# Layer a's input projection with one level of Strassen over pairs of column chunks

**Profiler page.** One profiled execution on the slowest core, in us unless ns is written; L12 is line 12 of the kernel. 1 busy time (PEld: TensorE's weight loads), 2 busy tenths in 40 slices (PEclk: granted clock), 3 DMA queues, 4 the chain that ended last, 5 costly groups with the idle time before them and its releaser, 6 DMA issues. The chain is left out here.

```text
span 1202.8 us, 21633 instructions
## 1 busy us (share of the span) xinstructions
PE 1149.1 (96%) x8190; PEld 753.5 (63%) x8190; DVE 465.9 (39%) x1209; ACT 401.9 (33%) x942; POOL 386.9 (32%) x485
## 2 busy tenths in 40 slices
PE   8999999999899999899999999999998999898998
PEld 4676576577677783345544648565556978696543
DVE  2333333000155651144322301676674455645510
ACT  4111111111266640032211421766564344444300
POOL 0666555000000000048524201554555635352000
PEclk9999999999999999999999999999999999999999
DMA  7333334388111499516667872602004967665901
GB/s 276 140 140 139 139 116 161 147 295 301 49 62 37 162 390 386 197 42 244 244 245 252 319 254 69 206 1 71 2 1 110 258 158 231 191 179 145 276 24 52
DMA packets 87041, 201.85 MB, mean 168 GB/s; under 512 B 9962, under 2 KB 37530, under 8 KB 85786
## 3 DMA queue, kind: packets, MB, share of 16 engines
q1 hardware_dynamic: 86938, 200.47, 49.9%
HBM read 187.65 MB, written 75.37 MB: 219 GB/s over the span
## 5 line engine op out<-in xcount | busy, mean ns | idle before, releaser
L466 PE MATMUL bank<-region,la_hT 128*128 128x512 f32 x640 | 285.0, 601 | 1.0 <-DMA region<-in_a_w_in 1.0
L466 PEld LDWEIGHTS bank<-region,la_hT 128*128 128x128 f32 x640 | 173.3, 275 | 95.1 <-issue 44.2
L1432 PE MATMUL bank<-region,lb_oT 128*128 128x512 f32 (+1 forms) x448 | 187.4, 573 | 0.4 <-DVE lb_oT L268 0.4
L1432 PEld LDWEIGHTS bank<-region,lb_oT 128*128 128x128 f32 x448 | 83.8, 191 | 88.2 <-issue 84.2
L545 POOL TENSOR_TENSOR pa_swapped<-pa_normed,pa_tables 128x256 f32<-128x256 f32 (+1 forms) x60 | 50.1, 855 | 68.9 <-DVE pa_normed L560 68.9
L1792 POOL TENSOR_TENSOR x<-cs_chunks_turned 128x496 f32<-128x496 f32 x32 | 40.0, 1250 | 97.8 <-ACT cs_chunks_turned L1879 54.1
L2243 POOL TENSOR_SCALAR ab_probs<-ab_probs,ab_rec,lb_gates 128x128 f32<-128x128 f32 (+3 forms) x96 | 58.1, 619 | 33.7 <-DVE ab_rec L2289 33.6
L500 ACT ACTIVATE pa_squares<-bank 128x512 f32<-128x512 f32 (+1 forms) x30 | 16.0, 533 | 150.3 <-PE bank L466 142.8
L752 POOL TENSOR_TENSOR la_z<-la_z,aa_rec 128x512 f32<-128x512 f32 x4 | 4.2, 1042 | 184.5 <-DVE aa_rec L767 184.5
L1879 ACT ACTIVATE cs_chunks_turned<-bank 64x512 f32<-64x512 f32 x64 | 37.9, 593 | 62.6 <-PE bank L1733 62.4
L1877 DVE COPY cs_chunks_turned<-bank 64x512 f32<-64x512 f32 x64 | 43.7, 683 | 33.3 <-PE bank L1733 32.5
(11 more groups left out here) (355 smaller groups left out, 2005.7 us busy)
## 6 DMA issues: line engine op xcount, KB each, us to landing
region<-in_a_w_in SPq DMA_DIRECT2D x9, 2048.0 KB, 8.1
out_new_dil_s<-in_cache_dil SPq DMA_DIRECT2D x8, 2032.0 KB, 13.0
region<-in_cache_dil SPq DMA_DIRECT2D x13, 1024.0 KB, 13.8
region<-in_b_w_in SPq DMA_DIRECT2D x6, 2048.0 KB, 8.4
lb_qp<-in_cache_nsa_paged SPq DMA_DIRECT2D x32, 256.0 KB, 5.2
region<-in_cache_nsa_paged SPq DMA_DIRECT2D x32, 256.0 KB, 4.2
sb_sel_keys<-in_cache_nsa_paged SPq DMA_DIRECT2D x64, 128.0 KB, 3.3
sb_sel_values<-in_cache_nsa_paged SPq DMA_DIRECT2D x64, 128.0 KB, 3.9
```

The lines of the kernel that those rows point to most:

```text
L466: ins = nc.tensor.matmul(U[u.v % 3][:, :], permuted(hT[:, k, :], u.g, u.t), W[:, u.c % 2, k, :], start=(k == 0), stop=(k == KC - 1))
L1432: ins = nc.tensor.matmul(U[u.v % 3][:, 0:n], hT[:, k, u.t * P:(u.t + 1) * P], weight_rows(u, k), start=(k == 0), stop=(k == KC - 1))
```

**Old kernel.**

| quantity | value |
|---|---|
| median of 3 runs | 1206.18 us (1204.65 to 1207.6) |
| the profiled execution | 1204.56 us, its span 1202.8 us |
| PE busy over the span | 1149.1 us (96%) |
| DVE, ACT, POOL busy over the span | 465.9, 401.9, 386.9 us |
| stretch 60 to 120 us (q chunks): PE, DVE, ACT, POOL busy | 60.00, 23.49, 9.25, 38.46 of 60.00 us |
| stretch 240 to 300 us (v and z chunks): PE, DVE, ACT, POOL busy | 60.00, 0.00, 9.65, 0.00 of 60.00 us |
| moved by DMA in these two stretches | 140 and 302 GB/s |
| last matmul of the projection ends, next stage's first matmul starts | 323.1 and 324.4 us |

**Reference program.**

```python
def rms_norm(x, g):
    xf = x.astype(jnp.float32)
    y = xf * lax.rsqrt(jnp.mean(xf * xf, axis=-1, keepdims=True) + EPS)
    return (y * g.astype(jnp.float32)).astype(x.dtype)

def project_a(h, w_in, q_gain, k_gain, pos):     # h: (N, T, 1024), w_in: (1024, 5120)
    u = jnp.einsum('ntd,de->nte', h, w_in)
    qkv = u[..., :QKV_A].reshape(N, T, 3, N_GROUPS_A, HEADS_A, HEAD_DIM)
    z = u[..., QKV_A:]
    q = rope(rms_norm(qkv[:, :, 0], q_gain), pos)
    k = rope(rms_norm(qkv[:, :, 1], k_gain), pos)
    return q, k, qkv[:, :, 2], z
```

**Modification.** Two chunks of columns and the two halves of the 1024 rows make four weight blocks B11, B21, B12, B22 of 512x512; two halves of the tokens and of the rows make A11, A12, A21, A22. One level of Strassen's scheme (in Winograd's form) makes the product of a pair of chunks from seven block products instead of eight, each of 8 matmuls of 512 columns. VectorE makes the row sums S1 to S4 once, the weight sums (T1, T2, T4 and one in place of B12, 128x2048 each) in every pair, and adds the products: some are added in PSUM by TensorE itself, some by VectorE from the first product, which ScalarE keeps in SBUF. T1 and T2 lie in the buffer of x, which is loaded again at the end of the stage. The sample's tokens go as before, now with two chunks in one bank. All tokens are in dilated order throughout (tile t holds tokens t, t+4, ...), so the strides are gone from hT and there are 5 tables of rotations for 9. The turns of a pair's last six q or k tiles come in the next pair. The first masks are issued after the last output of values, then the four loads of x.

The diff, cut to its core:

```diff
-        back = TILES * np.arange(P)[:, None] + t - np.arange(SEQ)[None, :]
+        keys = TILES * (np.arange(SEQ) % P) + np.arange(SEQ) // P
+        back = TILES * np.arange(P)[:, None] + t - keys[None, :]
...
+    sp.dma_start(B[:, 0], w[:, 0:HK, 0:WA]).then_inc(S.lasting_sem("pa_b11"), 16)
     x_tile(1)
-    sp.dma_start(W[:, 0, 4:8, :], w[:, 4:8, 0:WA]).then_inc(S.lasting_sem("pa_w0"), 16)
+    sp.dma_start(B[:, 1], w[:, HK:, 0:WA]).then_inc(S.lasting_sem("pa_b21"), 16)
     x_tile(2)
+    sp.dma_start(B[:, 2], w[:, 0:HK, WA:2 * WA]).then_inc(S.lasting_sem("pa_b12"), 16)
     x_tile(3)
     for j in range(4):
         sp.dma_start(S.x[j * NS:(j + 1) * NS, TILES, :], xs).then_inc(S.s_x[TILES], 16)
+    sp.dma_start(B[:, 3], w[:, HK:, WA:2 * WA]).then_inc(S.lasting_sem("pa_b22"), 16)
...
+    ORDER = (("c11", 0), ("c11", 1), ("s", 0), ("c22", 0), ("c22", 1), ("c12", 0), ("c12", 1), ("c21", 0), ("c21", 1))
+    NE = len(ORDER)
     units = []
-    n_qk = n_lin = 0
-    for c in range(10):
-        for t in range(TILES + 1):
+    for p in range(PAIRS_A):
+        for kind, i in ORDER:
             u = Unit()
-            u.c, u.t, u.g, u.v = c, t, (c % 3 if c < 9 else 1), len(units)
-            u.s = t == TILES
-            u.set = rope_set(u)
-            u.R, u.H = P, (HA // 4 if u.s else HA)
+            u.n, u.p, u.kind, u.i = len(units), p, kind, i
+            u.s = kind == "s"
+            u.c = 2 * p + (kind in ("c12", "c22"))
+            u.t = TILES if u.s else i + 2 * (kind in ("c21", "c22"))
+            u.qk = p < 3
...
+        T = S.banks[6:8]
+        B11, B21, B12, B22 = (B[:, i] for i in range(4))
+        T1 = S.x[:, 0:2, :].rearrange("p t (k e) -> p (t k) e", k=2)
+        T2 = S.x[:, 2:4, :].rearrange("p t (k e) -> p (t k) e", k=2)
+        T4 = T1
+        top, bottom = slice(0, SEQ // 2), slice(SEQ // 2, SEQ)
+        A11, A12, A21, A22 = hT[:, 0:HK, top], hT[:, HK:, top], hT[:, 0:HK, bottom], hT[:, HK:, bottom]
+        S1, S2, S3, S4 = A21, rows_sum[:, 0], rows_sum[:, 1], rows_sum[:, 2]
...
+                for p in range(PAIRS_A):
+                    left, right = (slice((2 * p + 2 + e) * WA, (2 * p + 3 + e) * WA) for e in range(2))
+                    more = p + 1 < PAIRS_A
+                    store = store_keys if p < 3 else store_values
+                    at = p * NE
+                    if more:
+                        sp.wait_ge(s_smp, p + 1)
+                        sp.wait_ge(s_t1, p + 1)
+                        sp.dma_start(B11, w[:, 0:HK, left]).then_inc(s_b11, 16)
+                    for e in range(2):
+                        store(at + e)
+                    if more:
+                        sp.wait_ge(s_t4, p + 1)
+                        sp.dma_start(B21, w[:, HK:, left]).then_inc(s_b21, 16)
+                    store(at + 2)
+                    if p < 4:
+                        copy_kept(S, sp, 1, [2 * p, 2 * p + 1])
+                    else:
+                        copy_kept(S, sp, 2, [NB - 2, NB - 1])
+                    if more:
+                        sp.wait_ge(s_p7, 2 * (p + 1))
+                        sp.dma_start(B12, w[:, 0:HK, right]).then_inc(s_b12, 16)
+                    store(at + 3)
+                    store(at + 4)
+                    if more:
+                        sp.wait_ge(s_p3, 2 * (p + 1))
+                        sp.dma_start(B22, w[:, HK:, right]).then_inc(s_b22, 16)
+                    for e in range(5, NE):
+                        store(at + e)
                 a = S.where["prompt_mask"][0]
                 sp.dma_start(first_table[:, :], A["consts"][:, a:a + 6 * P]).then_inc(S.lasting_sem("aa_first_masks"), 16)
                 S.outs += [(s_kout[i], n_kout[i]) for i in range(4)] + [(S.s_vout, S.n_vout)]
+                sp.wait_ge(s_p4, 2 * PAIRS_A)
+                for t in range(TILES):
+                    sp.dma_start(S.x[:, t, :], A["x_prompt"][0, t * P:(t + 1) * P, :]).then_inc(S.s_x_again, 16)
...
+                def product(bank, rows_, weights_, i, first, done):
+                    for k in range(HK):
+                        ins = nc.tensor.matmul(bank[:, :], rows_[:, k, i * P:(i + 1) * P], weights_[:, k, :], start=(first and k == 0),
+                                               stop=(k == HK - 1), skip_group_check=True)
+                    ins.then_inc(done, 1)
...
+                def product_2(p, i):
+                    if i == 0:
+                        pe.wait_ge(s_b21, 16 * (p + 1))
+                    if p == 0:
+                        rows.ready(pe, i, HK)
+                    pe.wait_ge(s_kept, 2 * p + i + 1)
+                    product(S.banks[i], A12, B21, i, False, s_c11)
...
+                def product_5(p, i):
+                    pe.wait_ge(s_t1, p + 1)
+                    if p == 0:
+                        pe.wait_ge(s_s1, 1)
+                    else:
+                        pe.wait_ge(s_c12, 2 * (p - 1) + i + 1)
+                    product(S.banks[4 + i], S1, T1, i, True, s_p5)
+
+                def product_6(p, i):
+                    pe.wait_ge(s_t2, p + 1)
+                    if p == 0:
+                        pe.wait_ge(s_s2, 1)
+                    if i == 0:
+                        wait_used(pe, p, "s", 0)
+                    elif p:
+                        wait_used(pe, p - 1, "c21", 1)
+                    product(S.banks[2 + i], S2, T2, i, True, s_p6)
+
+                def product_7(p, i):
+                    pe.wait_ge(s_t3, p + 1)
+                    if p == 0:
+                        pe.wait_ge(s_s3, 1)
+                    pe.wait_ge(s_u2, 2 * p + i + 1)
+                    product(S.banks[2 + i], S3, B12, i, False, s_p7)
+
+                def product_3(p, i):
+                    if p == 0:
+                        pe.wait_ge(s_s4, 1)
+                    pe.wait_ge(s_c22, 2 * p + i + 1)
+                    product(S.banks[4 + i], S4, B22, i, False, s_p3)
+
+                def product_4(p, i):
+                    pe.wait_ge(s_t4, p + 1)
+                    pe.wait_ge(s_u3, 2 * p + i + 1)
+                    product(S.banks[2 + i], A22, T4, i, False, s_p4)
...
+                for p in range(PAIRS_A):
+                    at = p * NE
+                    behind = 1 <= p <= 3
+                    if behind:
+                        turn(at - 6)
+                        turn(at - 5)
+                    product_1(p, 0)
+                    if p == 0:
+                        turn_x(1)
+                    product_1(p, 1)
+                    if p == 0:
+                        turn_x(2)
+                    if behind:
+                        turn(at - 4)
+                        turn(at - 3)
+                    product_2(p, 0)
+                    if p == 0:
+                        turn_x(3)
+                    product_2(p, 1)
+                    if p == 0:
+                        turn_x(4)
+                    if behind:
+                        turn(at - 2)
+                        turn(at - 1)
+                    sample(p)
+                    product_5(p, 0)
+                    product_5(p, 1)
+                    if p < 3:
+                        turn(at)
+                        turn(at + 1)
+                    product_6(p, 0)
+                    product_6(p, 1)
+                    if p < 3:
+                        turn(at + 2)
+                    product_7(p, 0)
+                    product_7(p, 1)
+                    product_3(p, 0)
+                    product_3(p, 1)
+                    product_4(p, 0)
+                    product_4(p, 1)
...
+                def keep_product_1(p, i):
+                    act.wait_ge(s_p1, 2 * p + i + 1)
+                    if p:
+                        act.wait_ge(s_c21, 2 * (p - 1) + i + 1)
+                    nc.scalar.activation(first_product[:, i, :], S.banks[i][:, :], ACT.Copy).then_inc(s_kept, 1)
...
+                    behind = 1 <= p <= 3
+                    take = square if p < 3 else linear
+                    if behind:
+                        evacuate(at - 6)
+                        evacuate(at - 5)
+                    if p:
+                        (square if p < 4 else linear)(at - 1)
+                    keep_product_1(p, 0)
+                    if p == 0:
+                        x_tile(1)
+                    keep_product_1(p, 1)
...
+                def weight_sum_1(p):
+                    dve.wait_ge(s_b11, 16 * (p + 1))
+                    dve.wait_ge(s_b12, 16 * (p + 1))
+                    if p == 0:
+                        dve.wait_ge(rows.s_turned, 4)
+                        dve.wait_ge(rows.s_ss, 2)
+                    else:
+                        dve.wait_ge(s_p4, 2 * p)
+                    nc.vector.tensor_tensor(T1, B12, B11, ALU.subtract).then_inc(s_t1, 1)
+
+                def weight_sum_2(p):
+                    dve.wait_ge(s_b22, 16 * (p + 1))
+                    dve.wait_ge(s_t1, p + 1)
+                    if p == 0:
```

(191 more changed lines are left out.)

320 lines of the change are left out of this document (168 added, 152 removed).

**After the run.** The kernel now needs 1.4% more time.

The changed kernel takes 1223.8 us (median of 4 runs, 1222.18 to 1224.03), the kernel before 1206.4 us beside it: a ratio of 1.0137, 95% interval 1.0118 to 1.0157, so it is 17 us slower. The profiled execution spans 1222.0 us against 1202.8.

A forecast was written before the change was run, and what follows sets the result against it. The prediction took TensorE to bound the projection. Its terms, -36 + 12 + 8 + 4 = -12 us, gave 1194 us; it predicted 1193 us, range 1181 to 1204.

The forecast's parts named there:

- the waits in the three pairs: Projection, three pairs whose start meets the last six tiles' backlog: 4 us of TensorE waits in each, 12 us together.
- The saving: Projection on TensorE: 40 of 320 large matmuls fewer, 34 us, plus at most 2 us on the sample tiles.
- VectorE busy 40 of 60 us: Pairs with q and k: weight sums (9 us a pair) and adds (some 7 us) fall mostly off TensorE.
- over 4 us: Each q or k tile: 1.45 us for the root and 1.7 us for two swaps on GpSimd alone, over 4 us in all.
- GpSimd "as before": Pairs with q and k: GpSimd's busy time stays as before the change.
- 8 us of waits in pair 0: Pair 0: row sums, tables and three tiles pass one after another through VectorE and GpSimd before product 6, about 8 us.
- 4 us at the end of the stage: Stage end: masks issued behind the last values, with four loads of x before the barrier, cost 4 us.
- The other side that was named: Four pairs with q and k: VectorE-GpSimd lockstep costs 10 us each, not 4, for 1212 us; slower overall had chance 0.05.

**Why the prediction was wrong.**

The kernel took 1223.8 us where 1193 was forecast and 1181 to 1204 given as the range; the direction was wrong too.

**The main cause.** The change made TensorE's work on the projection some 36 us shorter and put it behind VectorE and GpSimd. For each q or k tile these two work in turn (GpSimd's mean square and root, VectorE's norm, GpSimd's swaps), and no tile followed the one before it in less than 5.4 us by the timeline. Before, a tile of matmuls and its turn took 7.4 us. Now the last six tiles of a pair come 3.4 us apart, and the change put VectorE's weight sums (2.28 us each, four a pair) and adds of products between. TensorE, which had waited 1.0 us in this stage, now waited 31.9 us, and the matmuls behind six of these waits took 14.3 us longer, partly at half the clock. Two runs show it from either side, with TensorE's work untouched: with GpSimd's root exchanged for a multiplication the kernel took 1205.5 us, with three quarters of VectorE's weight sums left out 1205.0 us. With both, another order and the late load of x it took 1185.0 us, 21 us below the kernel before. These kernels leave out work that the result needs, so they are no faster kernels to use; they show that TensorE's saving is real and was waited away.

In the terms of the forecast's sum, the waits in the three pairs came out 11 us larger, the halved clock added 14 us for which it had no term, and 4 us came behind this stage: nearly all of the 30 us between its 1194 us and the measured time.

**The saving, 34 us for an eighth fewer large matmuls and at most 2 us on the sample: right.** 40 matmuls at 0.859 us are 34.4 us, and the sample matmuls went from 19.5 to 18.3 us. The pair with v and z, which has no chain of tiles behind it, took 52.0 us for 59.4 us.

**VectorE busy 40 of 60 us, so its work is mostly off TensorE's path: this was the failing step.** The busy times were sized well (38.8 us measured for VectorE, 40.4 for GpSimd, in 69.3 us). But an average says nothing about two engines that wait for each other at each tile: while tiles are due, they pass one in 5.4 us at best, however idle each of them is. In the timeline each tile goes back and forth between them, VectorE idle 1.9 us for the root and 1.4 us for the swaps, GpSimd 0.8 us for the norm. The forecast had seen that the last six tiles of a pair back up into the next one, and counted 4 us of waits a pair for it; measured were 9.4, 8.2 and 5.6 us in pairs 1, 2 and 3, 23 us for 12. The tile was sized too small, "over 4 us" for 5.4. One reason is the mean that I read: the groups on the page mix forms ("+1 forms"), 1450 ns for the root and 855 ns for a swap, while the large tiles alone take 1638 and 976 ns. The other is that I left out the mean square and the norm, which stand in the chain between them.

**GpSimd "as before": wrong in its chain.** Its mean square took 2.94 and 2.24 us in pairs 1 to 3 where a whole weight sum ran on VectorE beside it, against 0.27 to 0.82 us where none did, and the sample tile's fell from 1.9 to 0.5 us on average when the sums were cut to a quarter. The Trainium skill, "GPSIMD Engine Reference", section "Key points", says that GpSimd shares its SBUF interfaces with VectorE and contends with VectorE instructions that have two SBUF inputs; the weight sums are such, and the trace agrees. The one of 2.24 us lies on the way to product 6: at 0.64 us, with the sums cut, that wait of 3.65 us was 1.6 us shorter. The one of 2.94 us cost nothing, for VectorE came to that tile's norm only after its second weight sum. So a part of what the weight sums cost reached TensorE through GpSimd.

**The halved clock: missing from the sum.** The runs of eight matmuls behind waits of 3.2 to 3.7 us took 8.8 to 10.1 us for 7.0, 14.3 us over six of them, with a granted clock of 0.50 to 0.66 in the windows behind. The Trainium skill, "TensorE: Matmul & The Clock Gate", section "What's actually happening", says that the throttled clock is the default and activity releases it; that fits the clock behind the waits. But this is not 14 us of cause on its own: when 24 useless matmuls filled the six waits and kept the clock up there, the kernel took 1222.3 us, for the chain then made TensorE wait later. A wait and the slow stretch behind it have to be read together, 45.5 us of them in this stage, and both go when the chain gets shorter.

**8 us of waits in pair 0, for row sums, tables and three tiles ahead of product 6: right in size** (0.35 + 1.00 + 3.50 + 3.20 = 8.05 us of waits for other engines), with some luck: 6.7 us of them are for these tiles, and 1.35 us are for hT before them. The 3.0 us of slow clock behind were not counted.

**4 us at the end of the stage, for masks and loads of x issued before the barrier: right as far as the barrier**, which TensorE reached and then waited for 5.70 us instead of 1.33. Half the clock in the first microseconds of the next stage was not counted; the kernel was 15.2 us late where this stage starts and 16.0 us where it ends. With x loaded later and the masks issued earlier this wait was 2.99 us and the kernel took 1220.0 us.

**The other side that was named** (the lockstep of VectorE and GpSimd costs 10 us in each of four pairs, 1212 us; with the other terms these add to 1214 us) was the right mechanism and still too small: waits and slow clock came to 11.1, 12.9, 14.2 and 7.4 us in pairs 0 to 3. I gave slower a chance of 0.05 with the mechanism already written down.

**What to carry to other kernels.**

Before taking work off the engine that is always busy, ask how long the chain behind it is per unit, counted through all engines that wait for each other, with the added work put where it stands in their programs: 5.4 us a tile was hidden behind 7.4 us of matmuls, and came to light when nine tiles, four weight sums and ten adds of products had to pass in 56 us of TensorE's work (58.3 us of a pair less 2.3 us of waits, in the kernel that took 1185.0 us), the last six tiles 3.4 us apart. Busy shares of 56 and 58% hid this: GpSimd stood idle for 14.4 us at a stretch in the second half of a pair, until the first of the six tiles was there, and the work that came then was late into the next pair. When a wait is found, move it before believing in its releaser: here two exchanges in the order of instructions took 10 us of waits from a product, put 14 us on the turns behind it, and won nothing that could be told from noise.

**What the runs showed of the hardware.**

- The same product of eight matmuls behind a wait of about 3.4 us took 8.8 us or 10.0 us for 7.03: the granted clock was 0.50 to 0.66 in the windows cut right behind such waits, but the slow stretch was not equally long.
- Shorter waits are not safe: with three quarters of the weight sums left out, waits of 2.06 us before product 6 were followed by 8.80 us, and of the three waits of 1.8 us before product 2 one was followed by 8.80 us and two by 7.10. In the kernel that took 1185.0 us a wait of 1.89 us was followed by 8.80 us in pair 0.
- A GpSimd instruction on 4 elements a row took 1.9 us on average (2.24, 2.24 and 1.25 us) when a VectorE subtraction of 128x2048 with both inputs in SBUF had started before it, 0.2 us before the long ones and 1.2 us before the short one, and 0.5 us when that had 512 columns.
- Reading the stationary operand with a stride of four elements cost TensorE next to nothing: tiles of the gate chunk, read so, came every 6.87 us before, 0.859 us a matmul, as the unstrided products do after. The load of the operand itself took 308 ns for 190, and it showed only at the head of a run: eight matmuls behind turns took 7.15 us strided and 7.03 us not.
